# Token mixing of a streaming encoder block: another placing of the convolution taps, the LayerNorm steps and the slot's tail

## The diff under test

It touches only the list and what `lnsum` does in it. (1) `conv` steps of tile t are spread between the last `lnsum` step of tile t-1 and the first of tile t, in proportion to TensorE time less VectorE time; for the last tile up to the last `post` of slot 7. (2) `lnsum` moves from after the second GLU pair to after the fourth, and is in three steps; its squares go to three parts of `L` instead of one. The LayerNorm steps after it move back by two TensorE steps or so. (3) `t12` of an eighth comes after the next eighth's second product, instead of at the end of its own. (4) In the slot's tail, the last `PV`, `nrm`, one `turn` and two `att_t` come ahead of the output projection.

```diff
-DVE_US = dict(u=0.7, nrm=0.65, t12=2.1, post=2.6, lnsum=4.2, lnst=1.0, lndg=1.2, lnap=1.4, uT=0.7)
-TAP_US = 1.37
+DVE_US = dict(u=0.7, nrm=0.65, t12=2.1, post=2.6, lnsum=1.4, lnst=1.0, lndg=1.2, lnap=1.4, uT=0.7)
+NTAP = 62
...
     if C:
-        late = {("gb", 1): [("lnsum", t - 1, 0)], ("qk", 1): [("ls", t - 1, 0), ("lnst", t - 1, 0)], ("qk", 2): [("lndg", t - 1, 0)],
-                ("qk", 3): [("lb", t - 1, 0)], ("qk", 4): [("lnap", t - 1, 0)], ("qk", 5): [("lnap", t - 1, 1)],
-                ("qk", 6): [("uT", t - 1, 0), ("lnap", t - 1, 2)], ("qk", 7): [("uT", t - 1, 1), ("lnap", t - 1, 3)],
-                ("v", 0): [("uT", t - 1, 2)], ("v", 1): [("uT", t - 1, 3)]}
+        late = {("gb", 3): [("lnsum", t - 1, 0)], ("qk", 0): [("lnsum", t - 1, 1)], ("qk", 1): [("lnsum", t - 1, 2)],
+                ("qk", 3): [("ls", t - 1, 0), ("lnst", t - 1, 0)], ("qk", 4): [("lndg", t - 1, 0)], ("qk", 6): [("lb", t - 1, 0), ("lnap", t - 1, 0)],
+                ("qk", 7): [("lnap", t - 1, 1)], ("v", 0): [("uT", t - 1, 0), ("lnap", t - 1, 2)],
+                ("v", 1): [("uT", t - 1, 1), ("lnap", t - 1, 3)], ("v", 2): [("uT", t - 1, 2)], ("v", 3): [("uT", t - 1, 3)]}
...
             out += S[i:i + 1]
+            if i == 1 and h and C:
+                out.append(("t12", t - 1, h - 1))
...
-        if C:
-            out.append(("t12", t - 1, h))
+    if C:
+        out.append(("t12", t - 1, 7))
+    if A:
+        out += [("PV", t, 7), ("nrm", t, 7)]
+    if more:
+        out.append(("turn", t + 1, 2))
+    if A:
+        out += [("att_t", t, 0), ("att_t", t, 1)]
     for b in range(4):
...
-        if more and b < 2:
-            out.append(("turn", t + 1, 2 + b))
-        if b == 0 and A:
-            out += [("PV", t, 7), ("nrm", t, 7)]
-    if A:
-        out += [("att_t", t, c) for c in range(3)]
+        if more and b == 0:
+            out.append(("turn", t + 1, 3))
+        if A and b == 1:
+            out.append(("att_t", t, 2))
...
-    credit, taps = 0.0, []
-    for s in steps:
-        if s[0] == "lnsum":
-            while taps and taps[0][1] == s[1]:
-                out.append(taps.pop(0))
-                credit -= TAP_US
-        out.append(s)
-        if s[0] == "u" and s[2] == 1:
-            taps += [("conv", s[1], k) for k in range(62)]
-            credit = max(credit, 0.0) if len(taps) > 62 else 0.0
-        credit = min(credit + PE_US.get(s[0], 0.0) - DVE_US.get(s[0], 0.0), 20.0)
-        while credit > 0 and taps:
-            out.append(taps.pop(0))
-            credit -= TAP_US
-    return out
+    at = {s: n for n, s in enumerate(steps)}
+    left = [PE_US.get(s[0], 0.0) - DVE_US.get(s[0], 0.0) for s in steps]
+    first = 0
+    for t in range(NT):
+        begin, end = at[("lnsum", t - 1, 2) if t else ("u", 0, 1)] + 1, at[("lnsum", t, 0)]
+        if t + 1 == NT:
+            end = at[("post", t - 1, 3)]
+        out += steps[first:begin]
+        total, done, gone = sum(left[begin:end]), 0.0, 0
+        for n in range(begin, end):
+            out.append(steps[n])
+            done += left[n]
+            while gone < min(NTAP, NTAP * done / total):
+                out.append(("conv", t, gone))
+                gone += 1
+        out += [("conv", t, k) for k in range(gone, NTAP)]
+        first = end
+    return out + steps[first:]
...
# ScalarE
-                            act.activation(out=L[:, 1, :], in_=cacc[:, (4 * t) % 6, :], func=AF.Square).then_inc(s_sq, 1)
-                            for cc in range(1, 4):
-                                if cc > 1:
-                                    act.wait_ge(s_sum, 6 * t + cc + 2)
-                                act.activation(out=L[:, 2, :], in_=cacc[:, (4 * t + cc) % 6, :], func=AF.Square).then_inc(s_sq, 1)
+                            for cc in range(3):
+                                act.activation(out=L[:, 1 + cc, :], in_=cacc[:, (4 * t + cc) % 6, :], func=AF.Square).then_inc(s_sq, 1)
+                        elif kind == "lnsum" and i == 1:
+                            act.wait_ge(s_sum, 6 * t + 4)
+                            act.activation(out=L[:, 2, :], in_=cacc[:, (4 * t + 3) % 6, :], func=AF.Square).then_inc(s_sq, 1)
```

More of the change, by code:

```diff
@@ L758, in _ @@
                                            func=AF.Identity).then_inc(s_v, 1)
-                        elif kind == "lnsum":
+                        elif kind == "lnsum" and i == 0:
                             act.wait_ge(s_conv, 124 * (t + 1))
@@ L928, in _ @@
                                 dve.tensor_tensor(out=L[:, 0, :], in0=L[:, 0, :], in1=a[cc], op=ALU.add).then_inc(s_sum, 1)
-                            for cc in range(1, 4):
+                        elif kind == "lnsum":
+                            for cc in ((1, 2), (3,))[i - 1]:
                                 dve.wait_ge(s_sq, 4 * t + cc + 1)
@@ L932, in _ @@
                                     dve.wait_ge(s_sum, 6 * t + cc + 2)
-                                dve.tensor_tensor(out=L[:, 1, :], in0=L[:, 1, :], in1=L[:, 2, :], op=ALU.add).then_inc(s_sum, 1)
+                                dve.tensor_tensor(out=L[:, 1, :], in0=L[:, 1, :], in1=L[:, 3 if cc == 2 else 2, :], op=ALU.add).then_inc(s_sum, 1)
                         elif kind == "lnst":
```

## The program it belongs to

```python
D_MODEL, SEQ, CHUNK, N_HEADS, HEAD_DIM, D_CONV, CONV_K, D_FF = 1024, 4096, 64, 8, 64, 512, 31, 2816

def token_mixer(h, ...):
    z = h @ w_in + b_in
    q, k, v, glu_a, glu_b, gate_a, gate_b = split(z)
    a = chunked_rel_attention(q, k, v, rel_bias) @ w_attn_o
    u = glu_a * sigmoid(glu_b)
    u = causal_dwconv(u, w_dw, b_dw)              # 31 taps over the positions, 512 channels
    u = silu(layer_norm(u, g_ln, b_ln))           # over the 512 channels
    cb = u @ w_conv_o + b_conv_o
    y = sigmoid(gate_a) * a + sigmoid(gate_b) * cb
    return y @ w_mix_o

def conv_ffn(h, w_up, w_dw, b_dw, w_down):
    val, gt = split(causal_dwconv(h @ w_up, w_dw, b_dw))
    return (gelu(gt) * val) @ w_down

# per layer (one layer here)
h = rms_norm(x, g_pre_mix) * (1 + sc_m) + sh_m
x = x + gt_m * rms_norm(token_mixer(h, ...), g_post_mix)
h = rms_norm(x, g_pre_ffn) * (1 + sc_f) + sh_f
x = x + gt_f * rms_norm(conv_ffn(h, ...), g_post_ffn)
```

## The kernel as it stood

| what | value |
|---|---|
| time, median of 3 | 2702.6 us |
| the profiled execution | 2700.59 us, span 2699.2 us |
| cores, span | 2683.8 to 2699.2 us |
| PE (TensorE) busy | 2001.8 us, 74% |
| DVE (VectorE) busy | 1748.8 us, 65% |
| ACT (ScalarE) busy | 1185.9 us, 44% |
| POOL (GpSimd) busy | 401.8 us, 15% |

### Profiler output for the unedited kernel

One profiled execution on the slowest core, in us unless ns is written; L12 is line 12 of the kernel. 1 busy time (PEld: TensorE's weight loads), 2 busy tenths in 40 slices (PEclk: granted clock), 3 DMA queues, 4 the chain that ended last, 5 costly groups with the idle time before them and its releaser, 6 DMA issues. The chain is left out here.

```text
span 2699.2 us, 38056 instructions; the slowest of 8 cores (2683.8 to 2699.2 us)
## 1 busy us (share of the span) xinstructions
PE 2001.8 (74%) x10970; PEld 966.8 (36%) x11168; DVE 1748.8 (65%) x2670; ACT 1185.9 (44%) x2291; POOL 401.8 (15%) x771
## 2 busy tenths in 40 slices
PE   0367684976849768596782705999999999999997
PEld 0133342433425334253341302444434444444443
DVE  2166567685977859778597304858585767676673
ACT  0352452744637456273541303635353545444442
POOL 3000220000100000000000003222222222222211
PEclk9977677997979989798895957999999999999999
DMA  9806671533314233252330391020202020202011
GB/s 178 121 32 103 93 157 54 119 106 57 128 54 120 105 67 118 56 140 78 63 110 24 110 289 53 25 79 17 79 17 79 16 79 17 79 25 74 19 47 55
DMA packets 93913, 218.69 MB, mean 81 GB/s; under 512 B 30224, under 2 KB 52880, under 8 KB 92304
## 3 DMA queue, kind: packets, MB, share of 16 engines
q1 hardware_dynamic: 38304, 155.43, 17.0%
q0 software_dynamic: 44720, 43.52, 12.1%
q10 hardware_dynamic: 10688, 17.30, 2.0%
HBM read 219.38 MB, written 57.67 MB: 103 GB/s over the span
## 5 line engine op out<-in xcount | busy, mean ns | idle before, releaser
L1129 PE MATMUL ps_all<-sb_h2T,sb_wup 128*128 128x512 bf16 x2760 | 648.5, 387 | 74.1 <-DVE sb_acc L1217 68.8
L918 DVE SCALAR_TENSOR_TENSOR sb_cacc<-sb_u,sb_dv,sb_cacc 128x512 f32<-128x512 bf16 x960 | 648.0, 744 | 0.0
L1129 PEld LDWEIGHTS ps_all<-sb_h2T,sb_wup 128*128 128x128 bf16 x2816 | 270.0, 99 | 439.8 <-issue 154.6
L1180 ACT ACTIVATE sb_acc<-ps_all,sb_colv 128x512 f32<-128x512 f32 x352 | 273.1, 778 | 328.5 <-PE ps_all L1129 201.2
L1214 DVE SCALAR_TENSOR_TENSOR sb_acc<-ps_all,sb_colv,sb_acc 128x511 f32<-128x511 f32 x352 | 261.5, 743 | 122.7 <-ACT sb_tail L1184 121.1
L1144 PE MATMUL ps_all<-sb_wdn,sb_pr 128*128 128x512 bf16 x1376 | 306.7, 381 | 7.1 <-DVE sb_pr L1224 5.5
L1217 DVE SCALAR_TENSOR_TENSOR sb_acc<-ps_all,sb_colv,sb_acc 128x510 f32<-128x510 f32 x352 | 263.4, 748 | 38.7 <-DVE sb_acc L1214 2.8
L594 PE MATMUL ps_all<-sb_hT,sb_wA 128*128 128x512 bf16 x497 | 125.1, 411 | 178.7 <-ACT sb_G L735 177.7
L674 PE MATMUL ps_all<-sb_hT,sb_wg 128*128 128x512 bf16 x1012 | 250.9, 392 | 4.9 <-DMA sb_wg<-w_conv_o 3.2
L1144 PEld LDWEIGHTS ps_all<-sb_wdn,sb_pr 128*128 128x128 bf16 x1408 | 138.3, 98 | 173.2 <-issue 8.6
L1068 POOL TENSOR_TENSOR sb_acc<-sb_acc,sb_corr 128x2 f32<-128x2 f32 x352 | 116.5, 334 | 547.7 <-DVE sb_acc L1217 547.7
(11 more groups left out here) (146 smaller groups left out, 2480.7 us busy)
## 6 DMA issues: line engine op xcount, KB each, us to landing
sb_wg<-wgss SPq DMA_DIRECT2D x56, 768.0 KB, 4.3
sb_xin<-x SPq DMA_DIRECT2D x32, 512.0 KB, 4.2
sb_xres<-x SPq DMA_DIRECT2D x32, 512.0 KB, 4.7
x1s<-sb_xres SPq DMA_DIRECT2D x32, 512.0 KB, 3.3
sb_xpre<-x1s SPq DMA_DIRECT2D x32, 512.0 KB, 3.2
sb_xr<-x1s SPq DMA_DIRECT2D x32, 512.0 KB, 3.5
out<-sb_xr SPq DMA_DIRECT2D x32, 512.0 KB, 2.6
wupb<-w_up POOLq DMA_DIRECT2D x8, 1408.0 KB, 19.7
```

Of the source, the lines that this page charges most:

```text
L918: dve.scalar_tensor_tensor(out=a, in0=u2[t % 2][:, cc, k:k + T], scalar=wcol, in1=a, op0=ALU.mult, op1=ALU.add).then_inc(s_conv, 1)
L1129: mm = pe.matmul(ubank(g), lhsT=wup[:, dc, cch * 128:(cch + 1) * 128], rhs=h2T[t % 2][:, dc, :], start=(dc == 0), stop=(dc == 7))
L1180: act.activation(out=acc[g % 6][:], in_=ubank(g), func=AF.Identity, scale=colv[:, O_WFF + 88 + cch:O_WFF + 89 + cch], bias=colv[:, O_BFF + ...
```

## Timing with the edit

The kernel now needs 6.1% less time.

The kernel after takes 2536.1 us (median of 4 runs, 2532.7 to 2627.4). Its time over that of the kernel before is 0.9388, with a 95% interval of 0.9359 to 0.9416: of 2702 us, 165 us are saved. (The medians in this document are of all runs, while the ratios, and the microseconds saved that are worked out from them on 2702 us, leave out runs that the chip disturbed, so kernels are compared by their ratios.)

The account below looks back on a forecast made before the run. The prediction took the kernel to alternate between two limits, VectorE's convolution taps and the stall from their burst. Slots 140 us plus tail and clock 10 us, off 2702, gave about 2550; it predicted 2555 us, between 2500 and 2625.

Parts of the forecast that it names:

- The burst stops TensorE through ScalarE: Ahead of the LayerNorm sums: ScalarE waits 213.5 us for last taps, empties no bank; TensorE stands 177.7 and 41.9 us.
- The burst feeds itself through the credit: In the work list: the burst is booked against the next slot's credit, so taps start late and are left over again.
- some 22: Ahead of the LayerNorm sums: some 22 pairs of taps are left over again in the next slot.
- Seven stalls, some 210 us: On TensorE's path: seven stalls of about 30 us come off; their taps must go into VectorE's idle time.
- part of it comes back as small waits: Units waiting for VectorE pass delay to TensorE in small pieces; if these cost 160 of 210 us, about 2655 us.
- a slot takes 143 to 145 us for 164: In seven slots: each falls from about 164 us to 143 to 145, about 20 us less, 140 us together.
- a VectorE close to full: Strongest way to no gain: VectorE, asked for 90% at 134 us a slot, falls behind the new list; about 2655 us.
- VectorE fills only part of its holes: Inside the slot: VectorE waits 75.8 us for ScalarE before the gating; taps fill only part of such holes.
- the prediction's 121 us: In a slot of about 164 us before the change, VectorE works about 121 us.
- The tail and fewer stalls at a low clock give 10 us more: In the slot's tail and TensorE's clock of 0.88: reordering and fewer stalls give perhaps 10 us more.
- The sum: Whole kernel: 2702 - 150 is about 2550 us, with the FFN half untouched; the prediction given was 2555 us.
- the 140 us for the slots: In seven slots: about 20 us less in each, 140 us together.

## Afterwards

### Why the prediction was right, and where a term was off

The main cause of the gain is that VectorE no longer runs the rest of a tile's convolution taps in one burst ahead of the LayerNorm sums. In the kernel before, 42 tap operations ran for 27.9 us in one piece; ScalarE, which takes its steps in order, stood 29.9 us for the last of them with full PSUM banks behind it, and TensorE 29.7 us. With only the taps spread evenly, and nothing else of the change, the kernel took 0.9448 of the time before, 149 us less of the 165 us (0.9388) that the whole change saves, and ScalarE's wait for the last tap fell from 213.5 us to 2.0 us. Put back alone, as bursts of 21 tap steps in the otherwise changed kernel, the bursts took 145 us back, and bursts of 10 took 63 us.

Point by point:

- *The burst stops TensorE through ScalarE, which empties no PSUM bank while it waits for the last tap.* Right, and it held at another place too. With everything of the change but the taps' placing, the LayerNorm sums came two GLU pairs later, and TensorE's stall was recorded ahead of the LayerNorm matmul, as a wait for the sums: 180.3 us, and ScalarE's wait for the last tap 180.3 us. In one such slot TensorE stood 22.0 us with all four banks full; ScalarE, behind its own wait of 23.2 us, had emptied the first of them only 2 us before the end. The Trainium skill, TensorE: Matmul & The Clock Gate, section "Architectural detail", calls ScalarE's and VectorE's queues strict FIFO; the trace of the kernel before agrees: ScalarE's next GLU activation started at 964.98 us, behind the squares that had waited until 959.86. The Trainium skill, Perfetto Trace Analysis, section "Matmuls", advises rotating independent products through PSUM banks so that emptying overlaps them. The kernel does so with four banks, and a stop of 29.9 us in ScalarE, which empties them, went through to TensorE as 29.7 us.
- *The burst feeds itself through the credit.* Right, and it holds nine tenths of the gain: with only the debit of the flushed taps taken out, the kernel took 0.9461 of the time, 146 us less. One stall of 29.7 us was left. The burst was 21 steps (25 for the last tile), not "some 22".
- *Seven stalls, some 210 us, come off, part of it comes back as small waits, and a slot takes 143 to 145 us for 164.* The size was right within 3 us: a slot took 142 us (993 us over seven). TensorE's stalls of 219.6 us went (177.7 ahead of q/k, 41.9 in the last slot), and 158 us were saved in that stretch, so small waits did come back. But the prediction put them down to a VectorE close to full, and that is only part of it. With the taps alone spread, TensorE waited 35.5 us ahead of the LayerNorm's second pair of matmuls, 11.2 before the change, and ahead of the score products 15.7 us, where it had been 18.2. In the whole change the former is 13.6 us, and the latter 50.7 us, with another 16.1 us (0.2 before) ahead of the attention-value products. These came with the other parts of the change: the 16.1 us were there with gating and tail alone moved, and the score products' waits rise with ScalarE's wait for the gating: 1.9 us of that wait and 15.7 us ahead of the scores with the taps alone spread, 5.2 and 21.8 with gating and tail alone moved, 37.8 and 50.7 with all together.
- *VectorE fills only part of its holes.* Right. With 831.5 us of work in 1002 us it is 83% busy; the prediction's 121 us in a slot of 143 to 145 are 84%. Ahead of the gating it had waited 110 us for ScalarE (75.8 and 34.3 us) and now waits 33 us (21.0 and 12.3), and 27.5 us with the taps alone spread, so it is the taps that fill these holes.
- *The tail and fewer stalls at a low clock give 10 us more.* The tail's half is right, the clock's half is the step that missed. The gating a step later and the new tail gave 14 us by themselves (0.9949, interval 0.9927 to 0.997, 8 to 20 us), since TensorE's wait for the last gating ahead of the output projection fell from 33.2 to 3.2 us. Part of that came back ahead of the attention-value products (16.1 us for 0.2) and of the GLU products that follow (11.8 for 1.2). The clock gave nothing that shows. Its mean in the stretch rose from 0.88 to 0.94 of full speed, but it had been low mostly where TensorE stood: 0.60 over the 30 us of one stall, with 0.5 us of matmuls in them. The q/k products right behind the stalls did become faster, 384 ns a matmul for 412 (384 of them, 11 us), but the gate products became slower, 401 ns for 381 (896 of them, 18 us): behind one of the new waits, 2.84 us ahead of a score product, eight gate matmuls took 3.47 us at a granted clock of 0.52 and the next eight 1.89 us. The Trainium skill, TensorE: Matmul & The Clock Gate, section "What's actually happening", gives two levels of the clock, 1.2 GHz when idle and 2.4 GHz when busy. The trace agrees: 0.52 is near the lower, and the 0.60 of the stall is a mean of both.
- *The sum.* 2702 less 150 was put at about 2550, and the time at 2555 us; it is 2536 us. Of the sum's two terms, the 140 us for the slots were 149 us with the taps alone spread, and the 10 us for tail and clock were the tail's 14. Neither difference is clear of the noise of its run; only that of the total is (165 us, 158 to 173 by the interval).

The parts add up within their noise: 149 us for the taps (137 to 161 by the interval) and 14 us for the tail (8 to 20) make 163 of 165. That leaves no large effect for the later place of the sums when the taps are spread, but ten microseconds either way would not show; that place alone, with spread taps, was not tried.

In the two kernels with bursts put back, TensorE stands for the whole of a burst (29.5 us for one of 27.9), but a tap step in a burst, 1.33 us of VectorE, costs only 0.8 to 0.9 us in the end. Where the rest went can be read from the waits, though no run separates it. From the first to the last output-projection product, the kernel with bursts of 21 steps took 121 us more than the change (1114 for 993 us), while its waits ahead of the first LayerNorm matmuls were 193 us longer (202.9 for 10.1). TensorE got back 30 us ahead of the score products (20.4 for 50.7), 12 us ahead of the output projection (17.3 for 29.5), 18 us in the gate products (381 ns a matmul for 401) and 15 us in those of the output projection (388 ns for 418), and lost 13 us in the q/k products (419 ns for 384): with the burst gone, the rest of the slot runs less freely.

### What to carry to other kernels

When work is placed in idle time by a running credit, look at what happens at its deadline: a flush that is also booked as debt starves the next round and makes the same flush again, and one line can take it out (146 us here). A burst on one engine ahead of a result that all others need stops them for its whole length, at either of the two places tried here, and cost 0.6 to 0.74 of its length in the end (145 us for 223 us of held steps, 63 for 106, and 149 for the 201 us of the bursts in the kernel before); spread it over the whole stretch between two deadlines, in proportion to the time that the engine has left, even when that makes the engine look busy all through. Read the engines' busy tenths for a saw, and the longest single wait beside the sum: seven waits of 30 us are another thing than fifty of 1.5.

### What the runs showed that was not expected

The stall has no fixed place in the list, but keeps its cause. With the sums two GLU pairs later it left the q/k product (172.8 us with only gating and tail moved) and stood, 180.3 us, at the LayerNorm matmul, behind the same full banks. The time followed the length of the bursts: 151 steps cost 152 us at the first place and 121 steps 113 us at the second (0.9949 and 0.9807 of the time before, each against the 0.9388 of the change).

The gating a step later has a price of its own once the taps are spread. ScalarE waits 37.8 us for gating operations to free its projection buffer (32.7 and 5.1 us, L828), 0.5 us before and 1.9 us with the taps alone spread, and TensorE's waits ahead of the score products grow with it. In the stretch from the first to the last output projection the whole change is only 9 us ahead of the spread taps alone (993 for 1002 us), as it gains 30 us ahead of the output projection (29.5 for 59.6) and loses 35 ahead of the score products (50.7 for 15.7). Spread taps with the gating at its old place, and the rest of the change kept, was not tried.
